# Stick-breaking attention on one core: the second head's transposes move ahead of the previous pair's value products

## The chip, the cores and the metric

The kernel runs as one program on one core of a Trainium2 chip. The metric is the device time of one execution in microseconds (us); the median of three runs is the kernel's time. A profiled execution gives, beside its time, the start and duration of every instruction on each engine: PE (TensorE matmuls; PEld is its weight loads), DVE (VectorE), ACT (ScalarE), POOL (GpSimd) and SP (the DMA queue of SyncE).

## The reference, cut to what matters

Two layers over 1024 tokens of width 1024: layer 0 is stick-breaking attention with 16 heads of 64, layer 1 a convolution module, and each is followed by a mixture of experts. Only the attention is touched:

```python
for qb in range(S // Q_BLOCK):                      # Q_BLOCK = 128
    z = einsum('bhqd,bhkd->bhqk', qi, kj) * inv_sqrt_d   # kj, vj: keys 0 .. q1
    mask = s_idx < t_idx
    log_1m_beta = where(mask, log_sigmoid(-z), 0)
    acc = cumsum(log_1m_beta, axis=3, reverse=True) - log_1m_beta
    a = where(mask, exp(log_sigmoid(z) + acc), 0)
    outs.append(einsum('bhqk,bhkd->bhqd', a, vj))
x = x + g1 * (concat(outs) @ w_o)
```

## The kernel before

The attention is cut into 8 query blocks of 128 rows; block qb sees w = 128(qb+1) keys. The 16 heads go in 8 pairs, so that there are 64 pairs: pair p is block p // 8 and heads 2(p % 8) and the one after it, u = 0 and 1. Everything is float32, and a float32 matmul that is no transpose shows as two rows in the trace.

A pair passes through four engines. PE makes the **scores** of both heads (`scores`, L1123, and the mask added by L1126). ACT makes two sigmoids from each head's scores: `omegas` (L549) and `betas` (L556). DVE multiplies the omegas up by a scan (L778) and multiplies beta by it (L784): these are the head's **probabilities**. PE transposes them 128 columns at a time (`turn_probabilities`, L1136, below a *turn*), ACT copies the turned block from PSUM to SBUF (`keep_turned`, L568), and PE multiplies it with the values (`values`, L1148). After that come the output projection (`project`, L1165), which is laid over later pairs in pieces of two matmuls, and DVE's addition to x (L793, L795).

The order is written out by hand, one loop over steps p for each engine. The engines meet by semaphores alone, and each does its list in order. In step p PE does the scores of pair p, turns pair p-1, multiplies pair p-2 with the values, and from step 10 on does a piece of the projection. In step p ACT does, in this order: omegas of head 0, copies of head 0's turned probabilities of pair p-1, betas of head 0, omegas and betas of head 1, copies of head 1's turned probabilities of pair p-1, and after every fourth pair a copy of four heads' pairs of outputs (L576).

The turned probabilities go through two PSUM banks in turn. A head of up to 512 keys (qb below 4) is one *half*, a longer one is two: 512 keys and the rest. Before it writes half n, PE waits until ACT has copied half n-2, which was in the same bank:

```python
for k in range(turn_chunks(qb)):          # 1 for qb < 4, else 2
    n = chunks_before(g) + k              # halves of all heads before, + k
    if n >= 2:
        pe.wait_ge(probT_kept, n - 1)
    ... bank(4 + n % 2) ...
```

So with one half for each head the two heads of a pair use different banks; with two halves for each head, the second head's first half goes to the bank of the first head's first half. `values(p)` waits until all halves up to pair p are copied. DVE's multiplication waits until the same head's previous probabilities are turned. In the trace omegas, betas and probabilities are all parts of the buffer `hT`; the turned ones are in `hT` for even pairs and in `ring` for odd ones; `oT` and `bcA` hold the outputs that the projection reads.

Of the kernel before, what the change touches and what calls it, by code (L numbers as in the profile page):

```python
# [40 lines left out]
def trunk(nc, x, c_col, b_ada, final_g, vec_cols, b_out, b_router, w_router, w_ada, w_qkv, w_o, w_in, w_out,  # L41
# [10 lines left out]
    with ctx:  # L52
# [85 lines left out]
        def bank(b, n=1):  # L138
            return ps[:, 512 * b:512 * (b + n)]
# [62 lines left out]
        PAIRS = TT * DC  # L202

        def turn_chunks(qb):
            return 1 if qb < TT // 2 else 2

        def chunks_before(g):
            return sum(turn_chunks(h // HEADS) for h in range(g))
# [824 lines left out]
        def _(pe):  # L1033
# [80 lines left out]
            def scores(p):  # L1114
                qb, c = p // DC, p % DC
                w = (qb + 1) * P
                if p:
                    before = p - 1 if w <= 512 and p >= 2 else p
                    pe.wait_ge(sig_done, 2 * before)
                for n0 in range(0, w, 512):  # L1120
                    n1 = min(w, n0 + 512)
                    for u in range(2):
                        mm(z_of(p, u)[:, n0:n1], xq[HD * u:HD * u + HD, qb, c, :], kT[HD * u:HD * u + HD, c, n0:n1],  # L1123
                           start=True, stop=n1 < w)
                for u in range(2):
                    mm(z_of(p, u)[:, w - P:w], identb[:, :], maskb[:, :], start=False, stop=True).then_inc(z_done, 1)  # L1126

            def turn_probabilities(p, u):
                qb, g = p // DC, 2 * p + u
                pe.wait_ge(prob_made, g + 1)  # L1130
                for k in range(turn_chunks(qb)):
                    n = chunks_before(g) + k
                    if n >= 2:
                        pe.wait_ge(probT_kept, n - 1)
                    for s in range(4 * k, min(qb + 1, 4 * k + 4)):
                        ins = nc.tensor.transpose(bank(4 + n % 2)[:, (s - 4 * k) * P:(s - 4 * k + 1) * P],  # L1136
                                                  prob[:, u, s * P:(s + 1) * P], ident[:, :])
                    ins.then_inc(prob_turned, 1)

            def values(p):  # L1140
                qb, c = p // DC, p % DC
                pe.wait_ge(probT_kept, chunks_before(2 * p + 2))
                if p % 4 == 0 and p:
                    pe.wait_ge(oT_kept, p // 4)
                for s in range(qb + 1):
                    for u in range(2):
                        at = c * P + HD * u
                        ins = mm(bank(6)[HD * u:HD * u + HD, (c % 4) * P:(c % 4 + 1) * P], vt[:, s, at:at + HD],  # L1148
                                 probT[p % 2][:, u, s * P:(s + 1) * P], start=(s == 0), stop=(s == qb),
                                 skip_group_check=True)  # L1150
                ins.then_inc(av_done, 1)

            def project(qb, half, chunks):
                for c in chunks:
                    if c == 0:
                        if qb == 0 and half == 0:
                            pe.wait_ge(at_loaded[6], 16)
                            pe.wait_ge(at_loaded[7], 16)
                        if qb == TT - 1:
                            pe.wait_ge(sig_done, 2 * PAIRS)  # L1160
                        elif qb or half:
                            pe.wait_ge(wo_scaled, 2 * qb + half)
                    if c % 4 == 0:
                        pe.wait_ge(oT_kept, 2 * qb + c // 4 + 1)
                    ins = mm(wo_bank(qb, half), oTs[qb % 2][:, c, :], ring[:, half, 512 * c:512 * c + 512],  # L1165
                             start=(c == 0), stop=(c == DC - 1))
                    if c == DC - 1:
                        ins.then_inc(wo_done, 1)

            pe.wait_ge(proj_kept, 24)  # L1170
            for p in range(PAIRS + 2):
                if p < PAIRS:
                    scores(p)
                if 1 <= p <= PAIRS:
                    turn_probabilities(p - 1, 0)
                if p >= 2 and p <= PAIRS:
                    values(p - 2)
                if 1 <= p <= PAIRS:
                    turn_probabilities(p - 1, 1)
                if p >= 10:  # L1180
                    qb, piece = (p - 10) // DC, (p - 10) % DC
                    if qb < TT - 1:
                        project(qb, piece // 4, range(2 * (piece % 4), 2 * (piece % 4) + 2))
# [219 lines left out]
```

## Time and profile before

| what | value |
|---|---|
| median of 3 runs | 2501.63 us (2498.18 to 2501.63) |
| profiled execution | 2503.41 us, span of its instructions 2501.8 us |
| PE busy | 2176.7 us, 87% of the span |
| DVE busy, ACT busy | 1216.7 us (49%), 757.9 us (30%) |
| chain that ended last | PE 71%, DVE 18%, DMA 6% |
| attention's pairs, scores of the first to last turn of the last | 419 to 756 us |
| projections of the last block end | 775.6 us |
| mean granted TensorE clock | 0.925 of full speed |

The chain of work that ended last is followed back from the last instruction; its PE share says that for 71% of the span the end is set by PE. The attention takes about a seventh of the span. A busy share is a mean over stages with different limits, so the rows below are from the attention alone.

### The profile page before, as it was taken

What the parts mean: (1) busy time and instruction counts of PE and PEld (TensorE: products, weight loads), DVE (VectorE), ACT (ScalarE), POOL (GpSimd) and SP (SyncE); (2) the same over time, 40 slices, a digit from 0 to 9 for tenths busy, and PEclk for the clock granted to TensorE, in tenths of its full rate; (3) what the DMA queues carried; (4) which work ended last, traced back from release to release, by engine and by line L of the source; (5) the groups of instructions that cost most, each with busy time, mean ns of one, the idle gap of its engine ahead of it and who ended that gap; (6) DMA issues with size and microseconds to landing.
All of it is one profiled execution on the core that took longest, in us unless ns stands there. A gap on an engine that the chain in (4) does not pass through costs nothing.

```text
span 2501.8 us, 31928 instructions
## 1 busy us (share of the span) xinstructions
PE 2176.7 (87%) x11780; PEld 1143.2 (46%) x11781; DVE 1216.7 (49%) x1849; ACT 757.9 (30%) x1455; POOL 497.2 (20%) x531
## 2 busy tenths in 40 slices
PE   7999999999998599999995977555698599999992
PEld 2444444556665355555552433222254345555551
DVE  2356401788994322222225799999644322222225
ACT  3111102567773122222223232222411122222222
POOL 0001100000001112111113457657000111111113
PEclk8999998999999699999996988878799799999996
DMA  9266400005105274665864010010212388634645
GB/s 373 93 244 236 172 14 34 9 10 223 73 10 226 112 313 152 238 274 220 337 240 166 0 67 0 0 67 0 80 64 105 154 328 336 247 143 147 247 143 218
DMA packets 50836, 382.43 MB, mean 153 GB/s; under 512 B 8913, under 2 KB 9169, under 8 KB 33617
## 3 DMA queue, kind: packets, MB, share of 16 engines
q1 hardware_dynamic: 21938, 289.67, 28.7%
q0 software_dynamic: 28832, 91.88, 10.8%
q8 instruction: 42, 0.69, 0.1%
q14 instruction: 24, 0.20, 0.0%
HBM read 331.14 MB, written 50.37 MB: 152 GB/s over the span
## 4 chain that ended last, share of the span: by engine, by line
PE 71%; DVE 18%; DMA 6%; issue 3%; ACT 1%; POOL 0%; POOLq 0%; SPq 0%; DVEq 0%; ACTq 0%
PE ps L1244 20%; DVE kv L984 13%; PE ps L1226 11%; PE ps L1091 9%; PE ps L1335 5%; PE ps L1109 4%; PE ps L1165 4%; PE ps L1123 3%; PE ps L1136 3%; PE ps L1148 3%; DMA expert_rows<-hT 2%; PE ps L1233 1%; PE ps L1213 1%; DMA hT<-h_rows,idx_now 1%; PE ps L1040 1%
## 5 line engine op out<-in xcount | busy, mean ns | idle before, releaser
L984 DVE SCALAR_TENSOR_TENSOR kv<-kv,cols 128x1024 f32<-128x1024 f32 x148 | 327.8, 2215 | 5.3
L1244 PE MATMUL ps<-ring,hT 128*64 128x256 f32 x2496 | 285.3, 388 | 10.8 <-issue 4.7
L1288 PE MATMUL ps<-hT,ring 128*128 128x512 f32 x512 | 232.0, 616 | 69.5 <-DVE kv L977 67.3
L1244 PE MATMUL ps<-kv,hT 128*64 128x256 f32 x2624 | 290.8, 379 | 0.0
L465 POOL TENSOR_TENSOR kv<-kv 128x1024 f32<-128x1024 f32 x70 | 225.9, 3228 | 172.9 <-ACT kv L657 168.1
L617 ACT ACTIVATE hT<-ps 128x128 f32<-128x128 f32 x160 | 44.4, 278 | 682.2 <-PE ps L1244 682.2
L1244 PEld LDWEIGHTS ps<-kv,hT 128*64 128x64 f32 x2624 | 200.1, 137 | 101.3 <-issue 24.9
L1244 PEld LDWEIGHTS ps<-ring,hT 128*64 128x64 f32 x2496 | 194.3, 140 | 113.5 <-issue 42.9
L1091 PE MATMUL ps<-hT,ring 128*128 128x512 f32 x512 | 226.5, 601 | 1.6 <-ACT hT L497 1.6
L778 DVE TENSOR_TENSOR_SCAN pbuf<-hT 128x128 f32<-128x128 f32 (+7 forms) x128 | 173.3, 1354 | 47.6 <-ACT hT L549 47.3
L1288 PEld LDWEIGHTS ps<-hT,ring 128*128 128x128 f32 x512 | 100.9, 198 | 198.7 <-issue 141.6
L943 DVE COPY hT<-ps 128x128 f32<-128x128 f32 x160 | 46.7, 292 | 267.7 <-PE ps L1233 267.7
L938 DVE TENSOR_TENSOR hT<-hT,ps 128x128 f32<-128x128 f32 x160 | 45.3, 283 | 268.0 <-ACT hT L617 268.0
L1226 PE MATMUL ps<-kv,hT 128*64 128x512 f32 x656 | 158.8, 603 | 0.0
L657 ACT ACTIVATE kv<-kv,cols 128x1024 f32<-128x1024 f32 x78 | 87.9, 1147 | 229.1 <-POOL kv L465 117.9
L1091 PEld LDWEIGHTS ps<-hT,ring 128*128 128x128 f32 x512 | 98.8, 194 | 126.0 <-issue 123.2
L1226 PE MATMUL ps<-ring,hT 128*64 128x512 f32 x624 | 152.3, 607 | 0.0
L947 DVE TENSOR_TENSOR hT<-ps,bcC 128x512 f32<-128x512 f32 x80 | 55.4, 692 | 195.9 <-PE ps L1226 195.9
L607 ACT ACTIVATE hT<-ps,modc 128x64 f32<-128x64 f32 x328 | 106.2, 404 | 90.7 <-PE ps L1213 90.7
L424 POOL COPY idx_now<-slot_tok 128x1 int32 (+1 forms) x84 | 15.4, 183 | 576.7 <-PE ps L1213 295.3
L1335 PE MATMUL ps<-ring,hT 128*128 128x512 f32 x256 | 113.5, 603 | 10.6 <-ACT hT L671 10.6
L439 POOL DMA_DIRECT2D expert_rows<-hT x160 | 86.1, 538 | 176.8 <-DVE hT L947 170.3
(220 smaller groups left out, 2704.0 us busy)
## 6 DMA issues: line engine op xcount, KB each, us to landing
ring<-in_w_gate_up SPq DMA_DIRECT2D x32, 2048.0 KB, 9.3
kv<-in_w_gate_up SPq DMA_DIRECT2D x32, 2048.0 KB, 13.4
kv<-in_w_ada SPq DMA_DIRECT2D x20, 2048.0 KB, 8.2
ring<-in_w_down SPq DMA_DIRECT2D x16, 2048.0 KB, 14.5
kv<-in_w_down SPq DMA_DIRECT2D x16, 2048.0 KB
expert_rows<-hT POOLq DMA_DIRECT2D x160, 128.0 KB, 2.6
expert_rows<-ring POOLq DMA_DIRECT2D x2, 8192.0 KB, 25.0
ring<-in_w_qkv SPq DMA_DIRECT2D x6, 2048.0 KB, 12.6
```

The costliest lines, as they stand in the source:

```text
L465: nc.gpsimd.tensor_tensor(acc2, acc2, tapp[:, j % 2, :], ALU.add).then_inc(tap_added, 1)
L607: ins = nc.scalar.activation(xT[:, c, :], bank(4)[:, P * j + UNIT * h:P * j + UNIT * h + UNIT], ACT.Identity, bias=modc[:, 2 * l + 1, 0, c ...
L657: nc.scalar.activation(dst, upad[:, c % 2, j:j + T], ACT.Copy, scale=w_dw_c[:, c, j:j + 1]).then_inc(tap_made, 1)
L778: V.tensor_tensor_scan(pbuf[:, u, D - w:D][:, ::-1], omega[:, u, 0:w][:, ::-1], omega[:, u, 0:w], 1.0, ALU.mult, ALU.bypass).then_inc(scan ...
L984: step(V.scalar_tensor_tensor(cv[:, c, :], u[:, k:k + T], w_dw_c[:, c, k:k + 1], cv[:, c, :], ALU.mult, ALU.add))
L1091: ins = mm(bank(qk_bank(cc) + half), ring[:, j % 3, 512 * c + P * q:512 * c + P * q + P], hT[:, c, 512 * half:512 * half + 512], start=(c ...
L1109: ins = mm(bank(qk_bank(t) + half), hT[:, c, t * P:(t + 1) * P], ring[:, (4 + half) % 3, 512 * c:512 * c + 512], start=(c == 0), stop=(c = ...
L1165: ins = mm(wo_bank(qb, half), oTs[qb % 2][:, c, :], ring[:, half, 512 * c:512 * c + 512], start=(c == 0), stop=(c == DC - 1))
L1226: ins = mm(bank(6)[UNIT * t:UNIT * t + UNIT, :], haT[:, f, j, :], wd[:, D * (2 * j + f) + 512 * t:D * (2 * j + f) + 512 * t + 512], start= ...
L1244: ins = mm(bank(f)[UNIT * t:UNIT * t + UNIT, 0:2 * P], xT[:, c, :], wset[s][t][:, 512 * c + 256 * f:512 * c + 256 * f + 256], start=(c == ...
L1288: ins = mm(bank(g + 2 * part + half), ring[:, slot, 512 * k + P * (c % 4):512 * k + P * (c % 4) + P], hT[:, k, 512 * half:512 * half + 512 ...
L1335: ins = mm(bank(6 + n % 2), hT[:, c, t * P:(t + 1) * P], ring[:, (4 + half) % 3, 512 * c:512 * c + 512], start=(c == 0), stop=(c == DC - 1))
```

## The change

The second head's turn is put right behind the first head's; the value products of pair p-2 come behind both. Only PE's list changes.

```diff
                 if 1 <= p <= PAIRS:
                     turn_probabilities(p - 1, 0)
+                    turn_probabilities(p - 1, 1)
                 if p >= 2 and p <= PAIRS:
                     values(p - 2)
-                if 1 <= p <= PAIRS:
-                    turn_probabilities(p - 1, 1)
                 if p >= 10:
```

PE's instructions in one step of block 7 (1024 keys, two halves for each head), with the semaphores that each waits for; lines that begin with - are only before, with + only after:

```order
 L1136 MATMUL ps<-ident,hT 128x128 x3
+L1136 MATMUL ps<-ident,hT 128x128 [waits probT_kept,prob_made]
+L1136 MATMUL ps<-ident,hT 128x128 x3
+L1136 MATMUL ps<-ident,hT 128x128 [waits probT_kept]
+L1136 MATMUL ps<-ident,hT 128x128 x3
 L1148 MATMUL ps<-ring,kv 64x128 [waits probT_kept]
 L1148 MATMUL ps<-ring,kv 64x128 x15
-L1136 MATMUL ps<-ident,hT 128x128 [waits probT_kept,prob_made]
-L1136 MATMUL ps<-ident,hT 128x128 x3
-L1136 MATMUL ps<-ident,hT 128x128 [waits probT_kept]
-L1136 MATMUL ps<-ident,hT 128x128 x3
 L1165 MATMUL ps<-ring,oT 128x512 x2
```

The eight transposes of head 1, with their two waits for `probT_kept` (ACT's copies of head 0), moved from behind the 16 value products to ahead of them, directly behind head 0's last transposes; the value products now stand next to the projection.

PE's instructions in a step of block 0 (128 keys, one transpose for each head, no projection yet):

```order
-L1136 MATMUL ps<-ident,hT 128x128 [waits probT_kept,prob_made]
+L1136 MATMUL ps<-ident,hT 128x128 [waits probT_kept,prob_made] x2
 L1148 MATMUL ps<-ring,kv 64x128 [waits probT_kept]
 L1148 MATMUL ps<-ring,kv 64x128
-L1136 MATMUL ps<-ident,hT 128x128 [waits probT_kept,prob_made]
 L1123 MATMUL ps<-kv,xq 128x128 [waits sig_done]
```

Both heads' transposes now stand together, and the value products are followed by the next step's scores. The lists of ACT and DVE are the same in both kernels.

## Rows read from the trace of the kernel before

**Rows 1.** Sums by window: busy us and instructions per engine, granted clock, DMA.
```profile
core 0: us, PE busy (x) PEld busy (x) DVE busy (x) ACT busy (x) POOL busy (x), PEclk, DMA share, GB/s
420.00:436.00 16.00, 14.71 (x80) 8.40 (x80) 9.85 (x29) 10.21 (x47) 0.00 (x0) 0.56 0.27 113
446.00:501.00 55.00, 55.00 (x330) 27.29 (x328) 38.49 (x60) 31.46 (x84) 0.53 (x1) 1.00 0.03 11
541.00:691.00 150.00, 150.00 (x1170) 93.24 (x1166) 133.51 (x108) 111.78 (x202) 3.94 (x5) 1.00 0.31 123
691.00:756.00 65.00, 65.00 (x536) 41.89 (x536) 60.20 (x38) 49.63 (x73) 0.53 (x1) 1.00 0.03 9
```

**Rows 2.** Who waited for whom, PE matmuls, 419 to 756 us: total, times, longest.
```profile
PE ps L1123 <- ACT hT L556: 1.4, 1, 1.4
PE ps L1123 <- ACT kv L541: 1.1, 1, 1.1
```

**Rows 3.** Timeline, PE, step 61 (block 7): start, duration to the last end, instructions.
```profile
728.87 1.99 PE L1123 MATMUL ps<-kv,xq 64*128 64x512 f32 x8
...
730.91 1.04 PE L1136 MATMUL ps<-ident,hT 128*128 128x128 f32 x8
731.88 1.97 PE L1148 MATMUL ps<-ring,kv 128*64 128x128 f32 x32
733.78 1.09 PE L1136 MATMUL ps<-ident,hT 128*128 128x128 f32 x8
734.71 1.88 PE L1165 MATMUL ps<-ring,oT 128*128 128x512 f32 x4
736.52 0.70 PE L1123 MATMUL ps<-kv,xq 64*128 64x512 f32 x2
```

**Rows 4.** Timeline, ACT, the same step.
```profile
731.05 1.03 ACT L549 ACTIVATE hT<-ps 128x1024 f32<-128x1024 f32 x1 [1.87 <-PE ps L1126]
731.97 1.08 ACT L568 ACTIVATE hT<-ps 128x512 f32<-128x512 f32 x2
...
735.64 1.14 ACT L568 ACTIVATE hT<-ps 128x512 f32<-128x512 f32 x2
```

**Rows 5.** Timeline, ACT, the same step up to 732.4: the first copy alone.
```profile
731.97 0.59 ACT L568 ACTIVATE hT<-ps 128x512 f32<-128x512 f32 x1
```

**Rows 6.** Timeline, DVE, the same step: head 1's multiplication of the pair before.
```profile
730.29 1.23 DVE L784 TENSOR_TENSOR hT<-hT,pbuf 128x1024 f32<-128x1024 f32 x1
```

**Rows 7.** Timelines, PE and ACT, step 37 (block 4): head 0's turn, first copy.
```profile
569.93 0.71 PE L1136 MATMUL ps<-ident,hT 128*128 128x128 f32 x5
...
570.67 0.59 ACT L568 ACTIVATE hT<-ps 128x512 f32<-128x512 f32 x1
```

**Rows 8.** Timelines, PE, half clock: steps of block 0, one turn of block 1.
```profile
430.36 0.42 PE L1136 MATMUL ps<-ident,hT 128*128 128x128 f32 x1
430.71 0.70 PE L1148 MATMUL ps<-ring,kv 128*64 128x128 f32 x4
431.34 0.48 PE L1136 MATMUL ps<-ident,hT 128*128 128x128 f32 x1
431.74 0.59 PE L1123 MATMUL ps<-kv,xq 64*128 64x128 f32 x2
...
440.43 0.63 PE L1136 MATMUL ps<-ident,hT 128*128 128x128 f32 x2
```

**Rows 9.** Timelines, step 1: the sigmoid that PE's scores waited for, the scores.
```profile
420.82 0.30 ACT L556 ACTIVATE hT<-ps 128x128 f32<-128x128 f32 x1
...
421.17 0.49 PE L1123 MATMUL ps<-kv,xq 64*128 64x128 f32 x4 [1.39 <-ACT hT L556]
```

**Rows 10.** Timelines, step 64: the last probabilities on DVE, their turn on PE.
```profile
753.21 1.23 DVE L784 TENSOR_TENSOR hT<-hT,pbuf 128x1024 f32<-128x1024 f32 x1
...
754.64 1.09 PE L1136 MATMUL ps<-ident,hT 128*128 128x128 f32 x8
```

**Rows 11.** Sums by window in the second mixture of experts, columns as in rows 1.
```profile
1995.00:1997.00 2.00, 1.59 (x12) 0.69 (x10) 0.69 (x1) 0.00 (x0) 0.38 (x2) 1.00 1.05 451
```

## The prediction

> **What bounds the kernel now.** The change touches one list of one engine in one stage, so I read that stage alone, in this order: the sums by window, who PE waited for, and then one step as a timeline on PE, ACT and DVE. From 446 us on PE is busy in every microsecond of the windows, at the full granted clock [rows 1]; ACT has 49.6 of 65 us and DVE 60.2 of 65 in the last one, so both have room. Between 419 and 756 us the PE matmuls waited only twice, 1.4 and 1.1 us, both at the start of the loop [rows 2]. So PE is the bound of the 64 steps, and its list has no slack: a wait put into it lengthens the step by the whole of that wait, and a gap taken out shortens it. The trace's PE ends are modelled, so I count from start to start. Step 61 is 736.52 − 728.87 = 7.65 us [rows 3]. One turn takes (1.04 − 0.27)/7 = 0.11 us, 0.27 being the length of a single one, so head 0's eight turns are off PE's list at 730.91 + 8 × 0.11 = 731.79. The values start at 731.88: 0.09 more, which PE takes to change from 128×128 to 128×64 tiles. Head 1's turn lasts 1.09 against 1.04 of head 0, since the first turn after a change is some 0.05 longer.
>
> **What the change does in blocks 4 to 7.** Nothing is added or removed; one group moves ahead of another. It takes along its waits, and there is the cost. With two halves for each head, head 1's first half goes into the bank from which ACT is copying head 0's first half. ACT begins that copy only when omegas of head 0 are through: L549 runs from 731.05 and the copies start at 731.97 [rows 4]; the first alone takes 0.59 [rows 5], so it ends at 732.56. Before, PE spent this time on the values and came back at 733.78, long after. Now it arrives at 731.79 and stands for 0.77 us until the copy is done.
>
> To that come two small parts. A release of PE by ACT: the scores of step 1 start at 421.17, the sigmoid ended at 420.82 + 0.30 = 421.12 [rows 9], 0.05 by rounded rows; I take 0.06. And the first turn after the stand pays its weight load, 0.06 by the first turn after a change of tiles. So head 1's first four turns run from 732.62 to 732.62 + 0.06 + 0.44 = 733.12. The second half needs the second copy, done at 731.97 + 1.08 = 733.05 plus 0.06 = 733.11: just in time. The turn is off the list at 733.56; without any wait it would be off at 731.79 + 0.88 = 732.67. **The delay is 0.89 us.** Step 37, in block 4, gives the same from other rows [rows 7]: turns off at 569.93 + 0.55 = 570.48, copy done at 570.67 + 0.59 = 571.26, five turns after it end at 571.32 + 0.06 + 0.55 = 571.93 against 571.03 without a wait, 0.90. The copy is always of 512 columns and the sigmoid before it grows as the turn does, which is why the delay hardly depends on the block. I take 0.9 for the 30 steps 33 to 62: **27.0 us**.
>
> Does another wait end later? Head 1's probabilities of the pair before are made at 730.29 + 1.23 = 731.52 [rows 6], 0.3 before PE gets there, and in the few steps with DVE's additions still ahead of the copy. The values wait for copies of an earlier pair. ACT gets head 1's turned halves at 733.6 where it had them at 734.7, and copies them at 735.64 as before, since the sigmoids stand ahead in its list [rows 4]: its list gains nothing. DVE may multiply sooner, but it is not what PE waits for. Nothing pays the delay back within the step, and the next step begins with scores that are late by it, so omegas and copies are late by it too: the delay is paid anew in each step.
>
> Steps 63 and 64 go together. In step 64 there are no scores, and head 1's last turn already waits for DVE: the probabilities are done at 753.21 + 1.23 = 754.44, the turn starts at 754.64 [rows 10]. DVE's time does not move with PE's delay in step 63. So the turn starts at about 754.50, but the values, 1.90 us with a change of tiles (733.78 − 731.88, [rows 3]) and 0.09 for the change ahead of them, now come behind it: 1.90 + 0.09 − 0.14 = **1.9 us** for both steps.
>
> **The changes of tiles.** Where a projection follows (from step 10), before there were the changes turn to values and values to turn, and now turn to values and values to projection: the same number. Values to turn costs 0.10 + 0.05. Values to projection does not occur in the trace. Its bounds: nothing, as for turn to projection in [rows 3], which has no change of tiles; or 0.20 as for projection to scores (736.52 − 734.71 − 4 × 0.43 = 0.09, and 0.10 for the first scores, 0.70 long where the following take 0.59), whose weight load is of the same size as the projection's. I take the upper end, since every change that the rows show costs something, and so +0.04 for each of 53 steps (10 to 62), **+2.1 us**; the lower end would be −0.15, −8 us in all.
>
> In steps 2 to 9 there is no projection; values to turn falls away, and values to scores takes the place of turn to scores, which is a change already. At the half clock of this stretch [rows 1] one turn takes 0.21 (0.63 − 0.42), turn to values 0.35, values to turn 0.63, turn to scores 0.40, together 1.38 [rows 8]; the new order needs 0.21 + 0.35 + 0.63 = 1.19. With one half for each head the two heads have different banks, and the copies that they wait for are of the step before, so nothing is waited for here or in blocks 1 to 3. Eight steps by 0.19: **−1.5 us**.
>
> **Sum.** 27.0 + 1.9 + 2.1 − 1.5 = +29.5 us. What follows the attention is moved as a whole. The profiled execution took 2503.41 us (span 2501.8), 0.07% above the median of the runs; with the sum it would take 2532.9, and from the median 2501.63 it is 2531.1. I predict **2531 us**.
>
> **Rivals.** *The wait is not there* (no change): PE would find the bank free if the first copy were done by 731.79, 0.77 us sooner. Against it speaks that 1.03 us of omegas stand before the copy in ACT's list, which is unchanged. It would leave 2.1 − 1.5, 2502 us. Chance 0.04.
>
> *Fewer stops between tile shapes* (faster): if values to projection cost nothing, each of 53 steps gains 0.15, with steps 2 to 9 together 9.5 us: 2492 us. It decides only if the wait per step is below 9.5/31 = 0.3 us, that is, if the copies come 0.6 us sooner. For it speaks that the change turn to projection shows no gap, against it every change of shape in the rows. Chance 0.02.
>
> *The clock falls* (much slower): PE now stands about 0.7 us in each step of some 8.5. In 420 to 436 us PE was at the half clock for most of the time with 14.71 of 16 us busy [rows 1], behind pauses of 1.1 and 1.4 us [rows 2, 9]. Against it, 1995 to 1997 us kept the full clock with 1.59 of 2.00 us busy [rows 11]. A turn takes 0.21 us instead of 0.11 there, so PE's work doubles: one spell of 20 us would cost about 10 us (2541), half of the 210 us of PE work in blocks 4 to 7 about 105 (2636). The Trainium skill has this rule on its page "TensorE: Matmul & The Clock Gate", section "A second HAM failure mode: psum-queue depth-cycling": a PE that idles for a moment between groups of matmuls, because it cycles through PSUM banks, can swing between the two clocks. By that rule the half clock is what this change buys; the kernel before cycles through two banks as well, but without idling, and no trace here shows both together. Chance 0.07.
>
> **Range and chances.** The forecast, a delay near 0.9 us in each long step, has 0.87. Its own bounds: 0.77 a step without release and load, with values to projection at nothing, 23.1 + 1.7 − 8 − 1.5 = +15; and 0.97 with a second load, the change at 0.25, and nothing won in steps 2 to 9, 29.1 + 2 + 5 = +36. From runs that scatter by 3 us this is 2515 to 2539; the lower end needs all at once, so I start at 2520, and let the upper end take in one clock spell: 2520 to 2541. A difference of 0.2%, 5 us, is about what a measurement can tell from no change. Slower 0.94, within it 0.04, faster 0.02.
>
> **What would show it.** Right: on PE, head 1's first turn in blocks 4 to 7 idle for about 0.7 us before it, released by ACT L568; step length in block 7 about 8.5 us where it was 7.65; in block 0 about 2.1 where it was 2.3; blocks 1 to 3 as before within 0.05 a step. Wrong: head 1's turns directly behind head 0's with no gap in block 7; values to projection without a gap; a granted clock below 1.00 between 446 and 756 us; or DVE as the releaser of head 1's turn.

## The result and the profile after

| | before | after |
|---|---|---|
| median | 2499.91 us (2498.18 to 2501.63, 4 runs) | 2530.93 us (2529.36 to 2535.0, 4 runs) |
| profiled execution: time, span | 2503.41, 2501.8 us | 2529.36, 2527.7 us |
| granted clock, mean | 0.925 | 0.932 |

The ratio is 1.0127 (95% interval 1.0109 to 1.0144): slower by 31 us, 29 us against the median that the prediction was counted from.

The sums by window of the changed kernel (columns as in rows 1) show which stage changed:

```profile
420.00:436.00 16.00, 15.88 (x89) 9.09 (x89) 10.53 (x35) 9.45 (x45) 0.00 (x0) 0.52 0.21 91
436.00:446.00 10.00, 9.41 (x60) 4.84 (x60) 7.47 (x15) 6.70 (x24) 0.00 (x0) 0.91 0.01 2
446.00:541.00 95.00, 95.00 (x603) 49.80 (x601) 70.53 (x94) 58.04 (x135) 1.06 (x2) 1.00 0.04 12
541.00:691.00 150.00, 133.72 (x987) 79.89 (x985) 115.73 (x95) 95.94 (x177) 3.94 (x5) 1.00 0.31 123
691.00:772.00 81.00, 73.97 (x577) 45.59 (x579) 69.20 (x46) 56.19 (x83) 0.53 (x1) 1.00 0.03 8
```

From 446 to 541 us PE is as busy as before (steps of blocks 1 to 3); from there it has 133.72 of 150 and 73.97 of 81 us where it had all [rows 1]. From 446 us on the granted clock stays at 1.00. Who waited for whom, PE matmuls, 419 to 785 us, against two waits in [rows 2]:

```profile
PE ps L1136 <- ACT hT L568: 12.2, 16, 0.8
PE ps L1136 <- ACT ring L568: 11.9, 15, 0.9
PE ps L1123 <- ACT hT L556: 1.4, 1, 1.4
PE ps L1136 <- DVE hT L784: 1.3, 2, 0.7
```

There are 31 waits of a turn for ACT's copy, 24.1 us (12.2 + 11.9), and two for DVE, 0.59 us in step 10 and 0.72 in step 64. The timeline of step 61 on PE, the answer to [rows 3]:

```profile
754.28 1.99 PE L1123 MATMUL ps<-kv,xq 64*128 64x512 f32 x8
...
756.32 1.04 PE L1136 MATMUL ps<-ident,hT 128*128 128x128 f32 x8
758.12 1.06 PE L1136 MATMUL ps<-ident,hT 128*128 128x128 f32 x8 [0.76 <-ACT hT L568]
759.12 1.97 PE L1148 MATMUL ps<-ring,kv 128*64 128x128 f32 x32
761.01 1.98 PE L1165 MATMUL ps<-ring,oT 128*128 128x512 f32 x4
762.93 0.70 PE L1123 MATMUL ps<-kv,xq 64*128 64x512 f32 x2
```

and on ACT up to the first copy, the answer to [rows 4, 5]:

```profile
756.47 1.03 ACT L549 ACTIVATE hT<-ps 128x1024 f32<-128x1024 f32 x1 [2.92 <-PE ps L1126]
757.39 0.59 ACT L568 ACTIVATE hT<-ps 128x512 f32<-128x512 f32 x1
```

The copy ends at 757.98 (757.39 + 0.59) and head 1's turn starts at 758.12. In these 0.14 us PE also runs the wait for the copy, as an instruction of its own; these are such instructions from 756 to 764 us with their duration in ns (min/median/max) and the start of the first, which is this one, and of the last:

```profile
L1134 PEldq EVENT_SEMAPHORE  x2: 51/51/51, 758.0 to 761.7; - x2
```

The step takes 762.93 − 754.28 = 8.65 us instead of 7.65; ACT waits 2.92 us for the scores where it waited 1.87, so the delay goes round and is paid again in the next step. In block 0 the step got shorter. PE's timeline there, at the half clock, the answer to [rows 8]:

```profile
429.86 0.80 PE L1123 MATMUL ps<-kv,xq 64*128 64x128 f32 x4
...
430.78 0.64 PE L1136 MATMUL ps<-ident,hT 128*128 128x128 f32 x2
431.35 0.70 PE L1148 MATMUL ps<-hT,kv 128*64 128x128 f32 x4
431.97 0.58 PE L1123 MATMUL ps<-kv,xq 64*128 64x128 f32 x2
```

That is 2.11 us from scores to scores. In the trace of before, the scores ahead of the step in [rows 8] are

```profile
429.44 0.80 PE L1123 MATMUL ps<-kv,xq 64*128 64x128 f32 x4
```

and the next start at 431.74, 2.30 apart. And in step 64 head 1's last turn waits for DVE, as in [rows 10], but with the values behind it:

```profile
781.89 1.09 PE L1136 MATMUL ps<-ident,hT 128*128 128x128 f32 x8 [0.72 <-DVE hT L784]
782.91 1.97 PE L1148 MATMUL ps<-hT,kv 128*64 128x128 f32 x32
784.81 1.55 PE L1165 MATMUL ps<-ring,oT 128*128 128x512 f32 x3
```

The starts of each step's first scores in the timelines give the account by steps, in us, for one profiled execution of each kernel that ran (the experiments follow); the last column is the end of the last projection less the start of step 63:

| kernel | steps 0-10 | 11-32 | 33-62 | 63 to end |
|---|---|---|---|---|
| before | 28.52 | 98.31 | 198.27 | 31.59 |
| changed | 25.68 | 99.31 | 228.66 | 33.53 |
| e1, short blocks alone | 25.73 | 99.31 | 198.27 | 31.59 |
| e2, long blocks alone | 28.44 | 98.31 | 228.69 | 33.53 |
| e3, copies first | 28.39 | 100.45 | 223.25 | 36.68 |
| e4, projection between | 22.41 | 95.32 | 197.53 | 31.81 |
| e5, four blocks ahead | 23.05 | 99.31 | 208.29 | 32.65 |
| e6, two blocks ahead | 25.68 | 99.31 | 215.59 | 33.09 |
| e7, late piece | 24.73 | 95.32 | 194.96 | 31.82 |

From before to after the four parts change by −2.84, +1.00, +30.39 and +1.94, together +30.5 us. The first part says little, since the clock in it varies between executions (last section).

### The profile page after: what moved, and what is told of

The parts are those of the page before. It is cut to its first block, busy times and chain, and to the rows that moved or that the text cites. A ratio compares the mean times of both kernels' runs of the same rounds, so it can differ in the third digit from the quotient of the medians.

```text
span 2527.7 us, 31928 instructions
## 1 busy us (share of the span) xinstructions
PE 2172.4 (86%) x11780; PEld 1139.5 (45%) x11781; DVE 1217.7 (48%) x1849; ACT 756.7 (30%) x1455; POOL 496.2 (20%) x531
## 3 DMA queue, kind: packets, MB, share of 16 engines
q1 hardware_dynamic: 21938, 289.67, 28.4%
## 4 chain that ended last, share of the span: by engine, by line
PE 69%; DVE 18%; DMA 6%; issue 4%; ACT 3%; POOL 0%; POOLq 0%; SPq 0%; DVEq 0%; ACTq 0%
PE ps L1243 19%; DVE kv L984 13%; PE ps L1225 11%; PE ps L1091 9%; PE ps L1334 5%; PE ps L1109 4%; PE ps L1165 4%; PE ps L1148 3%; PE ps L1123 3%; PE ps L1136 3%; DMA hT<-h_rows,idx_now 2%; DMA expert_rows<-hT 2%; PE ps L1232 1%; PE ps L1212 1%; PE ps L1040 1%
## 5 line engine op out<-in xcount | busy, mean ns | idle before, releaser
L549 ACT ACTIVATE hT<-ps 128x128 f32<-128x128 f32 (+7 forms) x128 | 84.7, 662 | 126.9 <-PE ps L1126 117.2
```

## The experiments

Each ratio below is to the kernel before, measured beside the run.

**e1 and e2, the change cut in two.** The order is chosen by the step; e2 has `p > 32` in place of `p <= 32`. Against the changed kernel:

```diff
+                together = p <= 32
                 if 1 <= p <= PAIRS:
                     turn_probabilities(p - 1, 0)
-                    turn_probabilities(p - 1, 1)
+                    if together:
+                        turn_probabilities(p - 1, 1)
                 if p >= 2 and p <= PAIRS:
                     values(p - 2)
+                if 1 <= p <= PAIRS and not together:
+                    turn_probabilities(p - 1, 1)
```

For e1 was expected:

> The new order in steps 1 to 32 alone (all heads that they turn have one half), the old order from step 33 on. Theory (the cost is the stand before head 1's turn where both heads' first halves share a bank): no PE wait anywhere, a step of block 0 is 2.11 us instead of 2.31, steps of blocks 1 to 3 with a projection 0.05 longer, together about -2 us: 2498 us, no change that can be measured. Rival (turning early costs something in every block, by whatever means): 15 us slower, 2515.

Measured: 2497.89 us, ratio 0.9990 (0.9981 to 0.9999). For e2 was expected:

> The old order up to step 32, the new one in steps 33 to 64 alone. Theory: all of the loss is here, 30 steps by 1.0 us and 1.9 us for steps 63 and 64, 2532 us, with 31 PE waits of some 0.75 us on ACT's copies. Rival (half of it came from elsewhere, the clock or the stages behind the attention): 2516 us.

Measured: 2533.83 us, ratio 1.0140 (1.0124 to 1.0155). The PE waits of e2 on ACT's copies are those of the changed kernel:

```profile
PE ps L1136 <- ACT hT L568: 12.2, 16, 0.8
PE ps L1136 <- ACT ring L568: 11.9, 15, 0.9
```

and e1 has none. In the account each part has, to 0.1 us, what it has in the changed kernel: the loss is wholly in the steps whose heads have two halves. Where both heads have a bank of their own, the order costs 1.0 us in steps 11 to 32 and wins about 0.2 us in each of steps 2 to 8.

**e5 and e6, cover given back in doses.** From step 33 on the values of the first four (e5) or two (e6) key blocks stand between the turns, the rest behind both, so that the sums are complete. Against the changed kernel, without the lines that let `values` take a range of key blocks (`ahead` is 4 or 2 from step 33 on, else 0):

```diff
                 if 1 <= p <= PAIRS:
                     turn_probabilities(p - 1, 0)
+                    if ahead and p <= PAIRS:
+                        values(p - 2, 0, ahead)
                     turn_probabilities(p - 1, 1)
                 if p >= 2 and p <= PAIRS:
-                    values(p - 2)
+                    values(p - 2, ahead)
```

For e5 was expected:

> The changed kernel, but from step 33 on the value products of the first four key blocks (8 matmuls) stand between the two turns, the rest behind both. Theory (what is lost is the time that PE has no cover for): 8 by 0.11 us and the changes of shape bring PE to head 1's turn 1.1 us later, at 4.03 us of a step of block 7, behind the point 3.84 at which the copy lets it go: no PE wait. What stays is the change of shape between values and projection (0.05) and one more pair of changes (0.29): a step of block 7 of 8.0 us, 30 steps by 0.34 and short blocks as in the changed kernel, together +9.5 us: 2510 us. Rival (the loss comes from where the values end, next to the projection and late for their copy, not from the wait): 2525 us or more.

Measured: 2508.14 us, ratio 1.0030 (1.0019 to 1.0042). For e6 was expected:

> The same with two key blocks (4 matmuls) between the turns. Theory: PE comes 0.67 us later, at 3.59 of a step of block 7, still waits 0.25 us for the copy, starts head 1's turn at 3.84 as in the changed kernel, and has 0.44 us of values less behind it; the added changes of shape lie in the wait. A step of block 7 of 8.21 us, of block 4 of 6.27; 30 steps by 0.44 less than the changed kernel's 2531: 2518 us. Rival (a fixed price for each stop, however short): 2531 us or more, since there are two more changes of shape.

Measured: 2517.58 us, ratio 1.0066 (1.0050 to 1.0083). A step 61 of e6 on PE (its values are L1149, its projection L1167):

```profile
744.92 1.04 PE L1136 MATMUL ps<-ident,hT 128*128 128x128 f32 x8
745.90 0.66 PE L1149 MATMUL ps<-ring,kv 128*64 128x128 f32 x8
746.73 1.06 PE L1136 MATMUL ps<-ident,hT 128*128 128x128 f32 x8 [0.17 <-ACT hT L568]
747.72 1.53 PE L1149 MATMUL ps<-ring,kv 128*64 128x128 f32 x24
749.18 1.98 PE L1167 MATMUL ps<-ring,oT 128*128 128x512 f32 x4
751.09 0.70 PE L1123 MATMUL ps<-kv,xq 64*128 64x512 f32 x2
```

Head 1's turn starts 1.81 us behind head 0's (746.73 − 744.92), as in the changed kernel (1.80): the copy sets it, and the four matmuls put ahead of it come off the end of the step, 8.21 us instead of 8.65. With eight of them, in e5, no PE wait is left between 540 and 752 us, and step 61 is 742.21 − 734.21 = 8.00 us, head 1's turn starting with no wait marked:

```profile
734.21 1.99 PE L1123 MATMUL ps<-kv,xq 64*128 64x512 f32 x8
...
738.25 1.09 PE L1136 MATMUL ps<-ident,hT 128*128 128x128 f32 x8
...
742.21 0.70 PE L1123 MATMUL ps<-kv,xq 64*128 64x512 f32 x2
```

What is lost is the time that nothing covers, and it comes back matmul for matmul; the added changes of shape are free while they lie in the wait (e6) and cost 0.3 us when they don't (e5). No run gave the second head's first half a bank of its own in these blocks; that the shared bank sets the loss rests on the waits' releaser, on e1 against e2, and on these doses.

**e3, ACT's copies ahead of the sigmoid.** This is the one clear miss. Against the changed kernel:

```diff
-                if p < PAIRS:
-                    omegas(p, 0)
                 if 1 <= p <= PAIRS:
                     keep_turned(p - 1, 0)
                 if p < PAIRS:
+                    omegas(p, 0)
                     betas(p, 0)
```

Expected was:

> The changed kernel, and in ACT's list the copies of head 0's turned halves ahead of omegas of head 0 instead of behind. Theory (PE stands because omegas stand ahead of the copy): the first copy starts when the first half is turned, so head 1's turn comes 0.23 us sooner in a step of block 4, 0.33 in block 5, 0.44 in block 6; in block 7 DVE gets its omegas 1.6 us later and head 1's probabilities become what the turn waits for, at some 3.6 us behind the step's start instead of 3.84. Together about 10 us less than the changed kernel: 2521 us. Rival (the stand is the banks' or PE's own, whatever ACT does first): 2531 us. Rival (DVE, with its omegas late, becomes the bound of blocks 4 to 7): above 2540 us.

Measured: 2532.56 us, ratio 1.0133 (1.0118 to 1.0149), no gain. Step 37, block 4, first on PE (turns are L1135 here), then the copy on ACT:

```profile
575.15 0.72 PE L1135 MATMUL ps<-ident,hT 128*128 128x128 f32 x5
576.60 0.74 PE L1135 MATMUL ps<-ident,hT 128*128 128x128 f32 x5 [0.73 <-ACT hT L568]
```
```profile
575.86 0.60 ACT L568 ACTIVATE hT<-ps 128x512 f32<-128x512 f32 x1 [2.86 <-PE ps L1135]
```

The same step of the changed kernel on PE:

```profile
570.98 0.72 PE L1136 MATMUL ps<-ident,hT 128*128 128x128 f32 x5
572.46 0.74 PE L1136 MATMUL ps<-ident,hT 128*128 128x128 f32 x5 [0.76 <-ACT hT L568]
```

In e3 head 0's turn begins at 575.15, and ACT, which is idle by then, starts the copy of its first half 0.71 us later; the copy takes 0.60, and from its end to head 1's turn (the release) it is 0.14: 1.45 us from turn to turn, against 1.48 in the changed kernel (572.46 − 570.98). In block 4 the sigmoid had held the copy by next to nothing (0.74 us from turn to copy in [rows 7]); in blocks 5 and 6 the steps are 0.14 and 0.24 us shorter, less than the 0.33 and 0.44 expected: I had let ACT start the copy some 0.2 us sooner behind the turn than it does. Steps 33 to 62 gained 5.4 us all the same. It went elsewhere: DVE gets its omegas later, so that in block 7 and in the last step head 1's turn waits for DVE. Two turns of e3, of steps 63 and 64, on PE:

```profile
774.05 1.09 PE L1135 MATMUL ps<-ident,hT 128*128 128x128 f32 x8 [0.46 <-DVE hT L783]
...
782.35 1.30 PE L1135 MATMUL ps<-ident,hT 128*128 128x128 f32 x8 [2.37 <-DVE hT L783]
```

Against the changed kernel the end lost 3.2 us, steps 11 to 32 lost 1.1, and steps 0 to 10 lost 2.7, about what the clock alone makes there between two executions (last section). At the end the clock has a part too. Behind the wait of 2.37 us it fell, and the values behind the last turn take 3.38 us where the changed kernel's take 1.97:

```profile
780.00:782.30 2.30, 0.00 (x0) 0.00 (x0) 2.25 (x2) 0.72 (x2) 0.00 (x0) 1.00 0.00 0
784.00:787.00 3.00, 3.00 (x33) 2.83 (x30) 0.00 (x0) 0.28 (x1) 0.00 (x0) 0.58 0.00 0
```

So the wait is a chain of turn, copy and release, and the sigmoid ahead of the copy is no more than a part of it that grows with the block.

**e4, the projection as cover.** Now the cover has the tile shape of the turns. Against the kernel before:

```diff
                 if 1 <= p <= PAIRS:
                     turn_probabilities(p - 1, 0)
-                if p >= 2 and p <= PAIRS:
-                    values(p - 2)
-                if 1 <= p <= PAIRS:
-                    turn_probabilities(p - 1, 1)
                 if p >= 10:
                     ...
                         project(qb, piece // 4, range(2 * (piece % 4), 2 * (piece % 4) + 2))
+                if 1 <= p <= PAIRS:
+                    turn_probabilities(p - 1, 1)
+                if p >= 2 and p <= PAIRS:
+                    values(p - 2)
```

Expected was:

> Head 0's turn, then the projection's piece, then head 1's turn, then the values. Theory: 1.72 us of projection cover the 0.9 us of the copy as the values did, and since projection and turns use the same tile shape while values stand next to the scores, one change of shape a step goes away: 55 steps by 0.15 us, and 2 to 3 us in steps 2 to 9 as in the changed kernel, together about -10 us: 2490 us, a step of block 7 of 7.5 us instead of 7.65. Rival (changes of shape cost nothing that the order can save, values to scores paying what turn to values saved): 2498 us. Rival (only values can cover the copy): 2531 us.

Measured: 2492.22 us, ratio 0.9967 (0.9955 to 0.9979), below both kernels, though by 0.3% only against the kernel before. Step 61 on PE:

```profile
718.89 1.99 PE L1123 MATMUL ps<-kv,xq 64*128 64x512 f32 x8
...
720.93 1.04 PE L1136 MATMUL ps<-ident,hT 128*128 128x128 f32 x8
721.81 1.88 PE L1165 MATMUL ps<-ring,oT 128*128 128x512 f32 x4
723.53 1.04 PE L1136 MATMUL ps<-ident,hT 128*128 128x128 f32 x8
724.50 1.97 PE L1148 MATMUL ps<-ring,kv 128*64 128x128 f32 x32
726.39 0.70 PE L1123 MATMUL ps<-kv,xq 64*128 64x512 f32 x2
```

The step takes 7.50 us: both turns take 1.04, with no slow first one, and the one change of shape saved is the 0.15 of each step. Of the 9.6 us by which the account is shorter than before, 6.1 lie in steps 0 to 10, where the clock varies; 3.0 lie in steps 11 to 32. Steps 33 to 62 gained only 0.7 us and not 4.5 (30 by 0.15). In the next step the projection waits for DVE's addition (L793), whose result frees its PSUM bank:

```profile
729.79 1.98 PE L1165 MATMUL ps<-ring,oT 128*128 128x512 f32 x4 [0.32 <-DVE xq L793]
```

**e7, the old place in eight steps.** `piece_of(p)` is the projection's piece of step p. Against the changed kernel:

```diff
+                def piece_of(p):
+                    ...
+                late = p > 32 and (p - 10) % 4 == 0
                 if 1 <= p <= PAIRS:
                     turn_probabilities(p - 1, 0)
+                if late and p <= PAIRS:
+                    values(p - 2)
+                if not late:
+                    piece_of(p)
+                if 1 <= p <= PAIRS:
                     turn_probabilities(p - 1, 1)
-                if p >= 2 and p <= PAIRS:
+                if late:
+                    piece_of(p)
+                elif p >= 2 and p <= PAIRS:
                     values(p - 2)
-                if p >= 10:
-                    ...
```

Expected was:

> As in the run with the projection between the turns, but in the eight steps 34, 38, to 62, in which a new half of the projection begins, the old order: turn, values, turn, projection. Theory (in those steps the projection's first matmul waits for DVE's addition of the half before, which the earlier place meets too soon; they were 0.15 to 0.8 us longer than the steps beside them, 3.7 us in all): the wait goes, the change of shape saved there (0.15 each, 1.2 us) is given back, 2.5 us less: 2489.5 us, and no wait of the projection for DVE. Rival (these steps are long because DVE does two more operations in them and is the bound itself): 2492 us, and the wait is found at head 1's turn instead.

Measured: 2491.30 us, ratio 0.9959 (0.9946 to 0.9973). The times of e4 and e7 overlap, so that the medians do not show the gain; the account of steps 33 to 62 has 2.6 us (197.53 to 194.96), and no PE wait of the projection is left between 419 and 755 us, so that the theory of e7 holds as to its mechanism.

## Why the prediction was right

- *PE sets the steps and any wait in its list is paid in full.* Right: step 61 grew by the wait, ACT's and DVE's idle time with it. e5 and e6 show that it is paid matmul for matmul.
- *0.89 us of delay a step.* Slightly small. Off the list at 756.32 + 0.88 = 757.20 and starting at 758.12, head 1's turn is 0.92 late and its first transpose 0.02 slower (1.06 against 1.04): 0.94. The difference is the release: from the copy's end to the first transposition 0.14 us, where I had 0.06 and another 0.06 of slow first turn. I took the 0.06 from a wait of another kind: in step 1 ACT let the scores go, and in step 64 DVE lets the turn go, 0.05 us behind the product (780.61 + 1.23 = 781.84, then 781.89). The wait for the copy is an instruction of its own (0.05 us, L1134 above), and what the rest of the difference is, no run shows. Steps 33 to 62 took 30.39 us more, 1.01 each, where 0.9 + 0.04 was forecast: 2.2 us too little in this term.
- *The same in each block.* Right: step 37 in block 4 grew from 5.71 to 6.70 us, step 61 in block 7 from 7.65 to 8.65. The reason was told too simply: the sigmoid ahead of the copy is not what holds it in block 4, as e3 showed.
- *Values to projection costs 0.20.* Right: steps 11 to 32 took 0.045 more each (1.00 in 22), the projection's four rows 1.98 where they took 1.88. The lower bound, and with it the rival of fewer stops, is gone. That a change of shape can be saved was right, though: e4 saved one by another order. The Trainium skill says on its page "TensorEngine Tiling (Array Packing)", section "Key Properties", that changing the tiling mode drains TensorE; e4 fits that, with 0.15 us for a change saved, though no row shows the drain itself.
- *Steps 2 to 9 gain 0.19 each.* Right, 2.11 against 2.30. The account of steps 0 to 10 fell by 2.84 us and not 1.5, since the full clock also came back sooner (0.91 granted from 436 to 446 us, 0.51 before). That nothing would be waited for in blocks 1 to 3 was wrong once: in step 10 head 1's turn waits 0.59 us for DVE.
- *1.9 us in steps 63 and 64.* Right: 1.94.
- *The clock falls.* It did not: 1.00 from 541 to 772 us with PE busy 89 and 91%. The Trainium skill's page "TensorE: Matmul & The Clock Gate", section "A second HAM failure mode: psum-queue depth-cycling", has it that such idle moments can swing the clock; at the size that they have in the changed kernel they did not.

The sum of the attention, 29.5 forecast and 30.5 measured, so had its errors on both sides. The spans differ by only 25.9 us: outside the attention the profiled execution of the changed kernel was 4.6 us shorter, 1.15 of it ahead of the loop, which the change cannot have caused. The medians, 31 or 29 us apart, are the better measure, and that the forecast met the median within 0.1 us is chance.

## What to carry to other kernels

Work that stands between two uses of one buffer is cover, even where the trace shows no wait: before moving it, follow the buffer's chain (fill, release, copy, release) and see what covers it in the new order. If cover is needed, take work of the same tile shape, so that it costs no change of its own. And a step that is late is late again in the next one when its partner's work starts from it, so price it by the number of steps.

## What was not expected of the hardware

The length of the stretch at the half clock at the start of the loop varied between executions of the same list: the changed kernel and e5 are alike up to step 32, and the granted clock from 420 to 436 us was 0.52 in the one and 0.79 in the other, which made steps 0 to 10 25.68 and 23.05 us long. Of the traces, the two with the old order there (before, e2) have the longest steps 0 to 10, 28.5 us, but e3 with the new order has 28.4, so that no run shows whether the order has a part in it. The account of those steps therefore says little below 3 us. And pauses of 0.76 us in each step of 6.5 to 8.7 us, 31 of them, left the clock at 1.00, while behind the one of 2.37 us at e3's end it was 0.58 from 784 to 787 us.
